# A hybrid encoder layer on eight cores: the first projection unit on x as loaded, and the rows' square sums from a second copy of x

## The chip, the cores and the metric

One Trainium2 chip (trn2), all eight of its cores (two dies of four). The metric is the device time of the slowest core in microseconds; the median of the runs shown is 640.91 us.

## What is computed

One layer of an encoder for two independent sequences, a prompt of 1024 tokens and a sample of 512, both with 1024 channels, each with its own 256 memory tokens, all in fp32:

```
h = RMSNorm(x);  dq, dk, dv, gq, gk, gv = split(h @ w_in)
d_out = RMSNorm(softmax(dq1 dk1') dv - lam * softmax(dq2 dk2') dv)     # 4 heads, rotary on the first 16 of 64 dims
g_out = softmax(gq gk') gv                                             # 8 heads on 2 key heads, head norms, 2D rotary
x += [d_out | g_out] @ w_out
x += cross attention of RMSNorm(x) to RMSNorm(mem)                     # 4 heads of 256
x += (silu(a) * b) @ w_down,  [a|b] = DWConv3(RMSNorm(x) @ w_up)
y = RMSNorm(x)
```

RMSNorm divides each token's row by sqrt(mean of its squares + 1e-6) and multiplies by a gain per channel. The gain can be put into the weights (w * gain), and the division can be done on the product's rows, so that x itself goes into the matmul as it was loaded; the kernel does both.

## The kernel before

Each core owns a window of 206 tokens of one sequence (five cores the prompt, three the sample) and holds it with a token on either side as 208 columns, in two tiles of 128 and 80 rows (`Q_TILES`, tiles 8 and 9, called Q0 and Q1 here). The keys and values of the whole sequence are computed on every core: 1024 tokens, eight tiles of 128 (tiles 0 to 7). All x arrives turned, with channels on the partitions: `x_raw` [128, 8, 128] holds the eight 128-channel pieces of one tile of tokens, in a ring of three; `xq_raw` holds the window.

The input projection is done in six units of 384 columns of w_in. Units 0 to 3 are the heads of the differential attention: 128 columns of queries, which only the two window tiles need, and 256 of keys and values, which only the eight key tiles need. A projection of a tile (`proj`, L749) is an accumulation over eight channel pieces k. To keep fp32 accuracy on the fast fp32r format, each fp32 operand is split into a rounded high part and the rest (`_hi`, `_lo`) and each product is three matmuls: hi*hi (L770), hi*lo (L771), lo*hi (L772). The splits cost work elsewhere: ScalarE (ACT) copies x to `xk_hi` (L1110), VectorE (DVE) subtracts to make `xk_lo` (L1383); the weights of a piece of two k (`w_raw`, four pieces per unit) get their gain and rounding on GpSimd (POOL, L594) or ACT (L1128), and `wq_lo`, `wkv_lo` on DVE (L1374).

The row scales: ACT squares the turned tile into `x_sq` (L1119), DVE adds the eight pieces up (`part_sum`, L1391), PE sums over the partitions by a matmul with ones (L866, step `x_sum`, put in the middle of the tile's projection), DVE makes the mean (L1396), POOL takes it to the power -1/2 (`rstd`, L601), and only then can ACT scale the projection out of PSUM into `nat` (L1184). There are two PSUM banks for projections: the projection of a tile waits until `nat` of the tile two before it is written. After `nat`, POOL applies the rotation (`rope`, L614 to L622) and splits the values (L636, L640), PE transposes the queries or keys (step `qk`, L857), and ACT and DVE split the turned keys (L1151, L1152, L1454). `nat` has three buffers.

The order of every engine comes from one list, STEPS, made by `attention_steps` (L101); each engine walks it and does its own part, and SP issues all DMAs in that order on one queue. In unit 0 the tiles come in the order 0, 1, Q0, Q1, 2, ..., 7, in unit 1 and later Q0, Q1, 0, ..., 7. In unit 0 the step list loads, splits and squares tiles ahead of their projection, and from tile 3 on it also brings in the four weight pieces of unit 1. In unit 1 the first score blocks of the attention join, and from there on the list alternates projections, scores, softmax and mixing. After the units come the memory's keys and values, w_out, cross attention, and the feed-forward part; their weights come in 108 blocks of up to 512 KB.

Of the kernel before, what the change touches and what calls it, by code (L numbers as in the profile page):

```python
# [100 lines left out]
def attention_steps():  # L101

    steps, unturned, unroped = [], [], []
    for i in range(W_PIECES):
# [170 lines left out]
def build(nc, a):  # L275
    with ExitStack() as ctx:
# [152 lines left out]

        def squares_source(t):  # L430

            if t in Q_TILES:
                q0, r = QT[t - NK]
                return xq_raw[:, :, q0:q0 + r]
            return x_raw[:, RAW_TILES[t] % X_RAWS, :, :]

# [1362 lines left out]
```

## Time and profile before

| what | value |
|---|---|
| runs | 640.52, 640.91, 645.13 us (median 640.91) |
| profiled execution | span 639.9 us on its slowest core (core 5) |
| spans of its eight cores | 635.0 to 639.9 us, mean granted clock 0.967 to 0.975 |
| PE busy | 584.2 us (91%), 4718 matmuls |
| DVE, ACT, POOL busy | 440.7 (69%), 353.2 (55%), 241.1 us (38%) |
| DMA | 76.04 MB, mean 119 GB/s |
| the chain that ended last, by engine | PE 70%, DVE 8%, issue 7%, POOL 7%, ACT 5%, DMA 2% |

The page gives the span of the profiled execution, from its first to its last instruction, and no further time for it; the median of the runs is 1.0 us above that span. A fp32 matmul shows as two matmul records in the trace. "Granted clock" is the share of full speed that TensorE was given in a stretch: 1.0 is 2.4 GHz, 0.5 is 1.2 GHz.

### The profile page before, as it was taken

Reading aid. Unit: us, or ns where it says so; the run is one execution under the profiler, and the core shown is the slowest. Engines: PE = TensorE matmul, PEld = TensorE weight load, DVE = VectorE, ACT = ScalarE, POOL = GpSimd, SP = SyncE. Lnnn points to the kernel's source line nnn. Section 1 sums busy time; section 2 is a strip of 40 time slices with the busy share of each in tenths; the row PEclk is TensorE's granted clock in tenths of the full one; section 3 lists DMA queues with packets and bytes.
Section 4 is the critical chain, followed back from the end, with each engine's and each line's share of the span. In section 5 each row is a group of like instructions: output and inputs, shape, how many; then the busy total and the mean of one; then the engine's idle time right before and its main releaser. Section 6 shows DMA issues by size and latency. Waiting matters only on the chain.

```text
span 639.9 us, 14848 instructions; the slowest of 8 cores (635.0 to 639.9 us)
## 1 busy us (share of the span) xinstructions
PE 584.2 (91%) x4718; PEld 556.1 (87%) x4718; DVE 440.7 (69%) x826; ACT 353.2 (55%) x806; POOL 241.1 (38%) x486
## 2 busy tenths in 40 slices
PE   2887999999999888889999999999999999999994
PEld 1776889878888788779999898999999999999994
DVE  4887665573673672888877575657699999995441
ACT  4573536454447572757766474537466666665440
POOL 3567576675583782362111102610122323320000
PEclk9998799999999986989999999999999999999997
DMA  8544012001020132332243354335366656658531
GB/s 240 151 141 139 26 35 66 26 26 52 26 75 2 31 130 89 100 99 70 97 153 100 99 174 135 124 111 179 121 198 202 202 198 200 203 170 237 183 89 54
DMA packets 25339, 76.04 MB, mean 119 GB/s; under 512 B 3632, under 2 KB 6704, under 8 KB 25136
## 3 DMA queue, kind: packets, MB, share of 16 engines
q1 hardware_dynamic: 25264, 75.09, 37.5%
q8 instruction: 40, 0.66, 0.4%
q14 instruction: 35, 0.29, 0.2%
HBM read 74.24 MB, written 0.84 MB: 117 GB/s over the span
## 4 chain that ended last, share of the span: by engine, by line
PE 70%; DVE 8%; issue 7%; POOL 7%; ACT 5%; DMA 2%; DVEq 0%; POOLq 0%; ACTq 0%; SPq 0%
PE bank L743 10%; PE bank L745 9%; PE bank L744 9%; PE bank L770 5%; PE bank L771 5%; PE bank L772 5%; PE ps_s L743 5%; PE ps_s L744 5%; PE ps_s L745 4%; PE turned L884 2%; PE ps_o L911 2%; PE ps_s L788 2%; DVE wkv_lo L1374 1%; PE ps_s L787 1%; PE ps_m L911 1%
## 5 line engine op out<-in xcount | busy, mean ns | idle before, releaser
L1488 DVE TENSOR_TENSOR blk_lo<-blk_raw,blk_hi 128x1024 fp32r<-128x1024 f32 (+1 forms) x104 | 125.9, 1213 | 28.5 <-ACT blk_hi L1160 28.4
L1160 ACT CAST blk_hi<-blk_raw 128x1024 fp32r<-128x1024 f32 (+1 forms) x108 | 110.4, 1024 | 33.6 <-PE bank L745 31.1
L770 PE MATMUL bank<-wkv_hi,xk_hi 128*128 128x256 f32 x320 | 98.7, 308 | 18.8 <-DVE xk_lo L1383 11.5
L771 PE MATMUL bank<-wkv_lo,xk_hi 128*128 128x256 f32 x320 | 93.9, 294 | 0.0
L772 PE MATMUL bank<-wkv_hi,xk_lo 128*128 128x256 f32 x320 | 93.9, 293 | 0.0
L770 PEld LDWEIGHTS bank<-wkv_hi,xk_hi 128*128 128x128 f32 x320 | 64.7, 202 | 24.1 <-issue 24.1
L771 PEld LDWEIGHTS bank<-wkv_lo,xk_hi 128*128 128x128 f32 x320 | 65.0, 203 | 0.0
L772 PEld LDWEIGHTS bank<-wkv_hi,xk_lo 128*128 128x128 f32 x320 | 64.8, 202 | 0.0
L732 POOL TENSOR_TENSOR gated<-conv 128x206 f32<-128x206 f32 x22 | 32.1, 1461 | 86.5 <-DVE conv L1672 74.5
L745 PE MATMUL bank<-h_hi,blk_lo 128*128 128x208 f32 x224 | 61.6, 275 | 0.0
L744 PE MATMUL bank<-h_lo,blk_hi 128*128 128x208 f32 x224 | 61.6, 275 | 0.0
L743 PE MATMUL bank<-h_hi,blk_hi 128*128 128x208 f32 x224 | 61.4, 274 | 0.0
L1214 ACT ACTIVATE prob<-ps_s,neg_max 128x1024 f32<-128x1024 f32 (+1 forms) x32 | 35.7, 1116 | 40.0 <-DVE neg_max L1518 40.0
L696 POOL TENSOR_SCALAR prob<-prob,inv 128x1024 f32<-128x1024 f32 (+1 forms) x24 | 27.7, 1153 | 71.0 <-DVE inv L1464 71.0
L1184 ACT ACTIVATE nat<-bank,rstd 128x256 f32<-128x256 f32 (+2 forms) x50 | 22.5, 449 | 57.4 <-PE turned L857 33.0
L1454 DVE TENSOR_TENSOR key_lo<-turned,key_hi 64x128 fp32r<-64x128 f32 x80 | 23.0, 287 | 45.2 <-ACT key_hi L1152 44.5
L745 PE MATMUL ps_s<-h_hi,blk_lo 128*128 128x208 f32 x192 | 52.8, 275 | 0.0
L744 PE MATMUL ps_s<-h_lo,blk_hi 128*128 128x208 f32 x192 | 52.8, 275 | 0.0
L743 PE MATMUL ps_s<-h_hi,blk_hi 128*128 128x208 f32 x192 | 52.5, 273 | 0.0
L743 PE MATMUL bank<-g_hi,blk_hi 128*128 128x206 f32 x176 | 48.6, 276 | 0.1
L745 PE MATMUL bank<-g_hi,blk_lo 128*128 128x206 f32 x176 | 48.5, 275 | 0.0
L744 PE MATMUL bank<-g_lo,blk_hi 128*128 128x206 f32 x176 | 48.2, 274 | 0.0
(267 smaller groups left out, 1958.6 us busy)
## 6 DMA issues: line engine op xcount, KB each, us to landing
blk_raw<-in_blocks SPq DMA_DIRECT2D x100, 512.0 KB, 4.1
w_raw<-in_w_in_units SPq DMA_DIRECT2D x22, 384.0 KB, 3.2
x_raw<-in_x_turned SPq DMA_DIRECT2D x8, 512.0 KB, 6.8
blk_raw<-in_blocks SPq DMA_DIRECT2D x8, 384.0 KB, 3.3
x_raw<-in_mem_turned SPq DMA_DIRECT2D x2, 512.0 KB, 5.1
mem_raw<-in_mem_turned SPq DMA_DIRECT2D x1, 1024.0 KB, 4.8
xq_raw<-in_window_turned SPq DMA_DIRECT2D x1, 832.0 KB, 10.8
x<-in_window_turned SPq DMA_DIRECT2D x1, 832.0 KB, 6.6
```

The lines of the kernel that those rows point to most:

```text
L696: nc.gpsimd.tensor_scalar(prob[0:r, n % PROBS, :], prob[0:r, n % PROBS, :], inv[0:r, n % STATS:n % STATS + 1], 1.0, ALU.mult, ALU.mult).th ...
L732: nc.gpsimd.tensor_tensor(gated[:, i % 2, 0:OWN], conv[:, c, 0:OWN], conv[:, c + 1, 0:OWN], ALU.mult).then_inc(gate_done, 1)
L743: nc.tensor.matmul(out, l_hi, r_hi, start=first, stop=False)
L744: nc.tensor.matmul(out, l_hi, r_lo, start=False, stop=False)
L745: ins = nc.tensor.matmul(out, l_lo, r_hi, start=False, stop=last)
L770: nc.tensor.matmul(out, x[0][:, k, :], w_hi[:, k, :], start=k == 0, stop=False)
L771: nc.tensor.matmul(out, x[0][:, k, :], w_lo[:, k, :], start=False, stop=False)
L772: ins = nc.tensor.matmul(out, x[1][:, k, :], w_hi[:, k, :], start=False, stop=k == KT - 1)
L1160: nc.scalar.copy(blk_hi[:, b % RING, 0:k, :], blk_raw[:, b % RAWS, 0:k, :]).then_inc(blk_hi_done, 1)
L1214: nc.scalar.activation(prob[0:r, n % PROBS, :], ps_s[0:r, :], ACT.Exp, bias=neg_max[0:r, c:c + 1], accum_out=row_sum[0:r, c:c + 1]).then_i ...
L1454: ins = nc.vector.tensor_tensor(key_lo[rows, slot, tok], bank[rows, 0:P], f32(key_hi[u % 2][rows, m, tok]), ALU.subtract)
L1488: nc.vector.tensor_tensor(blk_lo[:, b % RING, 0:k, :], blk_raw[:, b % RAWS, 0:k, :], f32(blk_hi[:, b % RING, 0:k, :]), ALU.subtract).then_ ...
```

## The change

In unit 0 the three fp32r matmuls per product become one plain fp32 matmul on the loaded `x_raw` (or `xq_raw`) and on weights with their gain in fp32 (`wq_first`, `wkv_first`, in the same place as the rounded ones). So unit 0 needs no `_lo` of its weights and no split x; x is still split for units 1 to 5, but later, in the step list beside the tile's own projection. The square sums now come from a second copy of x, loaded with tokens on the partitions (`x_rows`, a ring of two): one ACT instruction squares a row and adds it up (`accum_out`), and POOL makes the mean and the power. The reduction on DVE, its mean and the matmul with ones are gone for all twelve tiles (ten of x, two of the memory). On SP each tile now has two loads; the one of x waits for the split and the projection of the tile three before, the one of the rows for the squares of the row tile two before.

```diff
@@ attention_steps
-    for i in range(W_PIECES):
-        steps += [("w_hi", 0, i), ("w_lo", 0, i)]
-        if i == 0:
-            steps.append(("x", 0))
-    steps += [("x_square", 0), ("x", 1), ("x_square", 1)]
+    steps += [("w_hi", 0, 0), ("x_load", 0), *(("w_hi", 0, i) for i in range(1, W_PIECES))]
+    steps += [("rows_load", 0), ("x_load", 1), ("rows_load", 1), ("x_square", 0)]
...
-    split = [0, 1, Q_TILES[0], *range(2, NK), NK + 2, NK + 3]
-    ahead = {s: [("x", t) for t in split[s + 2:s + 3]] + [("x_square", t) for t in order[s + 2:s + 3] if t < NK + 2] for s in range(NK + 2)}
+    def ahead(place):
+        loads = [("x_load", t) for t in order[place + 2:place + 3] if t < NK + 1] + [("rows_load", t) for t in order[place + 2:place + 3]]
+        return loads + [("x_square", t) for t in order[place + 1:place + 2] if t < NK + 2] + [("x", t) for t in order[place:place + 1] if t != Q_TILES[1]]
@@ project, and the loop over unit 1
-            steps.append(("proj_begin", t))
-            steps.append(("x_sum", t))
             steps.extend(("w_hi", 1, i) for i, s in enumerate(w_slots[0][0]) if s == place)
-            steps.extend(ahead[place])
+            steps.extend(ahead(place))
...
-            if u == 1 and 2 <= slot < 2 + MEM_TILES:
-                steps.append(("x_sum", NK + slot))
@@ tiles in SBUF
-        x_sq = at("x_sq", [P, KT, P], F32, 194.75)
-        part_sum = at("part_sum", [P, SUMS, P], F32, 137.5)
+        x_rows = at("x_rows", [P, X_ROWS, D], F32, 194.75)
+        wq_first, wkv_first = at("wq_first", [P, KT, P], F32, 77), at("wkv_first", [P, KT, 2 * P], F32, 85)
@@ SP
             def w_piece(u, i):
                 n = u * W_PIECES + i
-                if u:
-                    sp.wait_ge(w_split, n - 3 if n < W_PIECES + 2 else n - 1)
+                if n >= W_PIECES + 2:
+                    sp.wait_ge(w_split, n - W_PIECES - 1)
+                elif n >= W_PIECES:
+                    sp.wait_ge((w_hi_done, w_hi_act)[n - W_PIECES], 1)
...
                     sp.wait_ge(x_split, split_no(before) + 1)
-                    sp.wait_ge(squared, X_SUMS["x_sum", before] + 1)
+                    sp.wait_ge(proj_done, PROJ["proj", 0, before] + 1)
...
+            def rows_tile(t):
+                n = X_SQUARES["x_square", t]
+                if n >= X_ROWS:
+                    sp.wait_ge(squared, n - X_ROWS + 1)
...
+                sp.dma_start(x_rows[0:rows_of(t), n % X_ROWS, :], src).then_inc(rows_in[n % X_ROWS], 16)
@@ POOL, rows_rstd
+                pool.wait_ge(squared, n + 1)
+                nc.gpsimd.tensor_scalar(mean_sq[0:r, t:t + 1], mean_sq[0:r, t:t + 1], 1.0 / D, EPS, ALU.mult, ALU.add).then_inc(mean_done, 1)
                 pool.wait_ge(mean_done, n + 1)
@@ PE, proj
                 if u == 0:
...
+                    for k in range(KT):
+                        if t == unit_tiles(0)[0] and k % 2 == 0:
+                            pe.wait_ge((w_hi_done, w_hi_act)[k // 2 % 2], k // 4 + 1)
+                        if t in Q_TILES:
+                            ins = nc.tensor.matmul(ps[n % 2][0:r, 0:P], xq_raw[:, k, QT[t - NK][0]:QT[t - NK][0] + r], wq_first[:, k, :], start=k == 0, stop=k == KT - 1)
+                        else:
+                            ins = nc.tensor.matmul(ps[n % 2][:, 0:2 * P], x_raw[:, RAW_TILES[t] % X_RAWS, k, :], wkv_first[:, k, :], start=k == 0, stop=k == KT - 1)
+                    ins.then_inc(proj_done, 1)
+                    return
...
-                elif kind == "x_sum":
...
-                    nc.tensor.matmul((ps_m, ps_o)[n % 2][0:r, 0:1], part_sum[:, n % SUMS, 0:r], ones[:, 0:1], start=True, stop=True).then_inc(summed, 1)
@@ ACT, square_x
-                if n:
-                    act.wait_ge(added, n)
-                nc.scalar.activation(x_sq[:, :, 0:r], squares_source(t), ACT.Square).then_inc(squared, 1)
+                act.wait_ge(rows_in[n % X_ROWS], 16 * (n // X_ROWS + 1))
+                rows = x_rows[0:r, n % X_ROWS, :]
+                nc.scalar.activation(rows, rows, ACT.Square, accum_out=mean_sq[0:r, t:t + 1]).then_inc(squared, 1)
@@ DVE
-                nc.vector.tensor_reduce(part_sum[:, n % SUMS, 0:r], x_sq[:, :, 0:r].rearrange("p k c -> p c k"), AX.X, ALU.add).then_inc(added, 1)
...
-                nc.vector.tensor_scalar(mean_sq[0:r, t:t + 1], (ps_m, ps_o)[n % 2][0:r, 0:1], 1.0 / D, EPS, ALU.mult, ALU.add).then_inc(mean_done, 1)
@@ own_inputs
+        "x_rows": keys.reshape(NK, P, D), "window_rows": window, "mem_rows": mem.reshape(MEM_TILES, P, D),
```

Not shown are the renamed slices of the step walkers and two name lists. Two places in the order matter below.

On SP, around the nine small loads (lambdas, head gains, rotary tables of the GQA heads) that come with tile 2. Before:

```order
L541 DMA sub_gain<-in_diff_subln_g 128x1
L542 DMA head_gain<-in_gqa_q_norm_g 128x64
L543 DMA head_gain<-in_gqa_k_norm_g 128x64
L544 DMA axial_cos<-in_axial_cos 128x640
L545 DMA axial_sin<-in_axial_sin 128x640
L523 DMA x_raw<-in_x_turned 128x1024 [waits x_split,x_squared] x3
L513 DMA w_raw<-in_w_in_units 128x768 [waits w_split]
```

and now, from the fifth of the nine on (L515 is the load of an x tile, L529 that of its rows, L506 a weight piece of unit 1):

```order
L547 DMA sub_gain<-in_diff_subln_g 128x1
L548 DMA head_gain<-in_gqa_q_norm_g 128x64
L549 DMA head_gain<-in_gqa_k_norm_g 128x64
L550 DMA axial_cos<-in_axial_cos 128x640
L551 DMA axial_sin<-in_axial_sin 128x640
L515 DMA x_raw<-in_x_turned 128x1024 [waits x_split,proj_done]
L529 DMA x_rows<-in_x_rows 128x1024 [waits x_squared]
L515 DMA x_raw<-in_x_turned 128x1024 [waits x_split,proj_done]
L529 DMA x_rows<-in_x_rows 128x1024 [waits x_squared]
L506 DMA w_raw<-in_w_in_units 128x768 [waits w_hi_done]
```

Before, the loads of the first three key tiles and of the window were all issued ahead of the small ones. Now the loads of the rows of Q0, Q1 and tile 2 each wait for squares and stand ahead of the small ones, and the load of tile 3 (the first L515 here) stands behind them.

On ACT, from the first square on. Before:

```order
L1119 ACTIVATE x_sq<-x_raw 128x1024
L1110 CAST xk_hi<-x_raw 128x1024
L1119 ACTIVATE x_sq<-x_raw 128x1024
L1106 CAST xq_hi<-xq_raw 128x1664
L1119 ACTIVATE x_sq<-xq_raw 128x1024
L1184 ACTIVATE nat<-bank,rstd 128x256
L1110 CAST xk_hi<-x_raw 128x1024
L1119 ACTIVATE x_sq<-xq_raw 128x8x80
L1184 ACTIVATE nat<-bank,rstd 128x256
```

and now (L1128 squares and sums rows, L1122 and L1118 are the copies to `xk_hi` and `xq_hi`, L1193 is `nat`):

```order
L1128 ACTIVATE x_rows,mean_sq<-x_rows 128x1024 x2
L1122 CAST xk_hi<-x_raw 128x1024
L1193 ACTIVATE nat<-bank,rstd 128x256
L1128 ACTIVATE x_rows,mean_sq<-x_rows 128x1024
L1122 CAST xk_hi<-x_raw 128x1024
L1193 ACTIVATE nat<-bank,rstd 128x256
L1128 ACTIVATE x_rows,mean_sq<-x_rows 80x1024
L1118 CAST xq_hi<-xq_raw 128x1664
L1193 ACTIVATE nat<-bank,rstd 128x128
```

The square of the next tile and the split copy of the tile itself now both stand directly ahead of each `nat`; before, the copies ran one or two tiles further ahead.

## Rows read from the trace of the kernel before

**Rows 1.** The page, part 2: granted clock, 40 slices of 16 us
```profile
PEclk9998799999999986989999999999999999999997
```

**Rows 2.** Windows of core 5: PE, PEld, DVE, ACT, POOL busy; clock, DMA share, GB/s
```profile
5.00:10.00 5.00, 0.00 (x0) 0.00 (x0) 1.42 (x5) 2.44 (x3) 1.63 (x4) 1.00 1.01 308
...
45.00:50.00 5.00, 3.45 (x27) 3.24 (x27) 4.89 (x10) 2.62 (x5) 3.83 (x10) 1.00 0.09 11
...
55.00:60.00 5.00, 4.77 (x39) 4.35 (x37) 4.00 (x8) 1.40 (x5) 3.83 (x12) 1.00 0.65 184
...
65.00:70.00 5.00, 4.56 (x33) 4.30 (x32) 1.79 (x5) 3.96 (x13) 2.65 (x11) 0.52 0.27 82
70.00:75.00 5.00, 5.00 (x29) 4.29 (x28) 3.96 (x5) 2.95 (x9) 2.92 (x11) 0.80 0.00 0
```

**Rows 3.** Who waited for whom, 0 to 115 us: us in total, times, longest
```profile
ACT nat L1184 <- POOL rstd L601: 18.3, 8, 3.5
```

**Rows 4.** Timeline of PE; in brackets idle time and releaser
```profile
32.17 0.36 PE L770 MATMUL bank<-wkv_hi,xk_hi 128*128 128x256 f32 x1 [1.52 <-ACT nat L1184]
...
36.68 0.36 PE L770 MATMUL bank<-wkv_hi,xk_hi 128*128 128x256 f32 x1 [1.08 <-ACT nat L1184]
...
61.25 0.30 PE L770 MATMUL bank<-wq_hi,xq_hi 128*128 128x128 f32 x1 [1.48 <-ACT nat L1184]
...
66.06 0.36 PE L770 MATMUL bank<-wq_hi,xq_hi 128*80 128x128 f32 x1 [0.44 <-ACT nat L1184]
...
73.50 0.27 PE L857 MATMUL turned<-ident,nat 128*128 128x128 f32 x1
```

**Rows 5.** Groups of instructions, 0 to 110 us: busy us, mean ns, idle
```profile
L1391 DVE TENSOR_REDUCE part_sum<-x_sq 128x128 f32<-128x1024 f32 x11 | 21.3, 1936 | 1.6 <-ACT x_sq L1119 1.1 <-DVE lam L1417 0.3
L1374 DVE SCALAR_TENSOR_TENSOR wkv_lo<-w_raw,gains,wkv_hi 128x256 fp32r<-128x256 f32 x20 | 12.4, 619 | 0.0
L1119 ACT ACTIVATE x_sq<-x_raw 128x1024 f32<-128x1024 f32 x10 | 10.5, 1055 | 3.0 <-DVE part_sum L1391 2.9
L1383 DVE TENSOR_TENSOR xk_lo<-x_raw,xk_hi 128x1024 fp32r<-128x1024 f32 x8 | 9.8, 1226 | 2.8 <-ACT xk_hi L1110 2.6
L594 POOL TENSOR_SCALAR wkv_hi<-w_raw,gains 128x256 fp32r<-128x256 f32 x18 | 9.7, 538 | 0.0
...
L1110 ACT CAST xk_hi<-x_raw 128x1024 fp32r<-128x1024 f32 x8 | 8.4, 1047 | 0.1
...
L1152 ACT CAST key_hi<-turned 64x128 fp32r<-64x128 f32 x30 | 7.8, 261 | 0.3
...
L1184 ACT ACTIVATE nat<-bank,rstd 128x256 f32<-128x256 f32 x16 | 7.6, 472 | 24.0 <-POOL rstd L601 16.5 <-PE turned L857 7.4
...
L866 PE MATMUL ps_m<-ones,part_sum 128*128 128x1 f32 x12 | 2.1, 248 | 2.8 <-DVE part_sum L1391 2.8
...
L1214 ACT ACTIVATION_READ_ACCUMULATOR prob<-ps_s,neg_max 128x1 f32 x2 | 0.4, 192 | 0.0
```

**Rows 6.** Timeline of PE around the one fp32 matmul of 256 columns (L869)
```profile
96.23 0.60 PE L869 MATMUL ps_m<-mem_row,ones 128*128 128x256 f32 x2
96.48 0.47 PE L770 MATMUL bank<-wkv_hi,xk_hi 128*128 128x256 f32 x1
96.78 0.28 PE L771 MATMUL bank<-wkv_lo,xk_hi 128*128 128x256 f32 x1
96.90 0.29 PE L772 MATMUL bank<-wkv_hi,xk_lo 128*128 128x256 f32 x1
```

**Rows 7.** Timeline of ACT, waiting for the last weight piece
```profile
11.87 0.40 ACT L1128 ACTIVATE wq_hi<-w_raw_first,gains 128x128 fp32r<-128x128 f32 x1 [0.60 <-DMA w_raw_first<-in_w_in_units]
```

**Rows 8.** Timeline of the DMA issues, the first small one and the next tile
```profile
7.44 0.69 SPq L540 DMA_DIRECT2D lam_in<-in_lambda_q  x1
...
14.70 15.49 SPq L523 DMA_DIRECT2D x_raw<-in_x_turned  x3
```

**Rows 9.** The x tiles of 512 KB, 0 to 110 us
```profile
DMA to landing us min/median/max: 3.7/5.6/11.4
```

More of the change, by code:

```diff
@@ L263 @@
 W_HI = {(by, s[1], s[2]): n for by in (False, True) for n, s in enumerate([s for s in STEPS if s[0] == "w_hi" and scalar_rounds(s[1], s[2]) == by])}
-RAW_TILES = {s[1]: n for n, s in enumerate([s for s in STEPS if s[0] == "x" and s[1] not in Q_TILES])}
-X_RAWS, SUMS = 3, 4
+RAW_TILES = {s[1]: n for n, s in enumerate([s for s in STEPS if s[0] == "x_load" and s[1] not in Q_TILES])}
+X_RAWS, X_ROWS = 3, 2
 def score_owner(n):
@@ L392, in build @@
         w_hi_done, w_hi_act, w_split = sem("w_hi_done"), sem("w_hi_by_act"), sem("w_split")
-        x_hi_done, x_split, squared, added, summed = (sem(n) for n in ("x_hi_done", "x_split", "x_squared", "x_added", "x_summed"))
+        x_hi_done, x_split, squared = (sem(n) for n in ("x_hi_done", "x_split", "x_squared"))
         mean_done, rstd_done = sem("mean_done"), sem("rstd_done")
@@ L424, in build @@
         all_exps = 4 * DIFF_HEADS + 2 * GQA_HEADS
-        splits = [s[1] for s in STEPS if s[0] == "x" and s[1] < Q_TILES[1]]
+        splits = [s[1] for s in STEPS if s[0] == "x"]
         def split_no(t):
             return splits.index(Q_TILES[0] if t in Q_TILES else t)
[L430 to L435, printed above, removed]
         def raw_piece(u, i):
@@ L463, in w_slices @@
         def w_slices(u):
+            if u == 0:
+                return ((slice(0, P), wq_first, None), (slice(P, UNIT_COLS), wkv_first, None))
             kv = 1 if u == GQA_Q_UNIT else u % 2
@@ L535, in _ @@
                         sp.dma_start(xq_raw[:, :, :], a["window_turned"]).then_inc(xq_in, 16)
-                    elif t:
+                    else:
                         x_tile(t)
+                elif kind == "rows_load":
+                    t, = what
+                    rows_tile(t)
+                    if t == 1:
+                        sp.dma_start(rope_cos[:, :, :], a["rope_cos"]).then_inc(rope_in, 16)
+                        sp.dma_start(rope_sin[:, :, :], a["rope_sin"]).then_inc(rope_in, 16)
                     if t == 2:
@@ L545, in _ @@
                         sp.dma_start(axial_sin[:, :, :], a["axial_sin"]).then_inc(axial_in, 16)
-                elif kind == "w_hi" and what[0]:
+                elif kind == "w_hi":
                     w_piece(*what)
@@ L765, in proj @@
                     width = cols.stop - cols.start
-                    for k in parts:
+                    for k in range(KT):
                         if first and part == 0 and k % 2 == 0:
-                            pe.wait_ge(w_split, u * W_PIECES + k // 2 + 1)
+                            pe.wait_ge(w_split, (u - 1) * W_PIECES + k // 2 + 1)
                         out = ps[n % 2][0:r, col:col + width]
@@ L773, in proj @@
                     col += width
-                if parts[-1] == KT - 1:
-                    ins.then_inc(proj_done, 1)
+                ins.then_inc(proj_done, 1)
             def score(n):
@@ L846, in _ @@
             for kind, *what in STEPS:
-                if kind == "proj_begin":
-                    proj(0, what[0], range(KT // 2))
-                elif kind == "proj":
-                    proj(*what, range(KT // 2 if what[0] == 0 else 0, KT))
+                if kind == "proj":
+                    proj(*what)
                 elif kind == "qk":
@@ L858, in _ @@
                     ins.then_inc(turned, 1)
-                elif kind == "x_sum":
-                    t, = what
-                    n, r = X_SUMS["x_sum", t], rows_of(t)
-                    pe.wait_ge(added, n + 1)
-                    if n >= 2:
-                        pe.wait_ge(mean_done, n - 1)
-                    nc.tensor.matmul((ps_m, ps_o)[n % 2][0:r, 0:1], part_sum[:, n % SUMS, 0:r], ones[:, 0:1], start=True, stop=True).then_inc(summed, 1)
                 elif kind == "mem_row":
```

53 lines of the change are left out of this document (22 added, 31 removed).

## The prediction

> **What bounds the kernel now.** I read four views. First the granted clock over the whole span [rows 1]: full but for a few slices, two of them among the first five. Then windows of 5 us on the slowest core [rows 2]: from 70 us on PE is busy 5.00 of 5, so what comes after is PE's, and a shift of its start goes through to the end. Before that, at 45 to 50 us, PE is busy 3.45 of 5 and DVE 4.89: unit 0 is not PE's. Third the waits of the first 115 us [rows 3]: ACT's scaling out of PSUM (`nat`) waits 18.3 us in eight stretches for POOL's `rstd`, the end of the chain square, reduction, matmul with ones, mean, power. Last, PE's own timeline [rows 4]: tile 2 starts at 32.17, tile 3 at 36.68, unit 1's Q0 at 61.25, each after a wait for the `nat` two tiles back. From 32.17 to 61.25 are six tiles, 4.85 us each. Unit 1's Q1 starts at 66.06, again after a `nat` (that of tile 7), and its first key tile is done at 73.50, where its transposition starts. Between 65 and 72 the clock is half [0.52 and 0.80 in rows 2]. So the question is when unit 1's Q1 can start, and at which clock.
>
> **What is removed.** DVE loses a reduction of 1.94 us per tile and, at the start, the low parts of unit 0's weights, 8 x 0.62 and 8 of half the columns [rows 5]; the chain behind `rstd` shrinks from five engines' steps to two. PE loses twelve sums (0.25 us of busy time a record [rows 5], some 0.3 us each); the two of the memory lie in unit 1, where PE is full, and are 0.6 us of gain. In unit 0 the others lie in slack.
>
> **What is added on PE.** The one fp32 matmul of 256 columns and one fp32r matmul fill 96.23 to 96.78; fp32r matmuls follow each other by 0.12 (96.78 to 96.90) [rows 6]; so fp32 takes 0.43 us, three fp32r 0.36. A key tile takes 8 x 0.43 + 0.1 for the transposition = 3.55 us instead of 24 x 0.12 = 2.9. The bounds: 8 x 0.60 = 4.8 if its two records overlapped with nothing, and 8 x 0.24 = 1.9 if a record cost what an fp32r one does. I take 3.55, the row of the same shape. It lies inside the tile's period as I find it below, so it costs nothing here; if the clock is at half, 7 us, it does.
>
> The Trainium skill (FP8 and Floating Point Precision, TensorE Precision Notes) has true fp32 as four passes against one for the reduced format. By that a tile would be 8 x 4 x 0.12 = 3.85 us instead of 3.45; the trace has 3.6 fp32r matmuls' time, a little better than the rule. It changes only the rival in which PE sets the pace.
>
> **What is added on ACT.** The square takes 1.06 us as before plus a read of the accumulator, 0.19 [rows 5]; 1.25. Per key tile ACT has 1.25 + 1.05 (copy) + 0.47 (`nat`) + 4 x 0.26 (keys) = 3.8 us. POOL had 3.83 us of work in a window with one tile and one weight piece [55 to 60 in rows 2]; a mean of one column joins, bounded by 0.1 and by the 0.55 or so that one-column work takes; 4.1 to 4.4. Neither exceeds the period below.
>
> **What is added on the DMA queue.** 5.0 MB of rows. At a busy share of 1.01 the queue moves 0.308 MB/us [rows 2], and by 11.87 us the fourth weight piece had landed [rows 7], which with tile 0 makes 2.10 MB; I let the further bytes land in their order at that rate. Rows of 0 at 13.6, tile 1 at 15.3, rows of 1 at 17.0, the small tables 17.5, the window 20.2, rows of Q0 21.9, rows of Q1 23. PE starts earlier than now, as no split of x stands before it, but that is not what decides; ACT is: squares of Q0 21.9 to 23.2, copy of tile 1 24.2, its `nat` 24.7; squares of Q1, the window's copy (1664 columns, about 1.6 us), `nat` of Q0 27.9. Tile 2 needs that one and starts at 28.0, against 32.17 now.
>
> Then SP. The rows of tile 2 wait for the squares of Q0 (23.2), and behind them stand the nine small loads and only then tile 3. Those nine take SP from 7.44 to 14.70, 7.3 us [rows 8]; with an emptier queue I take 6, near nine times the 0.69 of the first; the bounds are 7.3 and half of it. So tile 3 is issued at about 29.6. An x tile lands 3.7 us after issue at best [rows 9]: 33.3. Tile 3 starts at 33.3 instead of 36.68; of 4.2 us won, 0.8 are given back.
>
> From there the period is the largest of five: PE 3.55; ACT 3.8; POOL 4.4; the queue, 1.05 MB per tile and 1.44 with a weight piece, 3.4 and 4.7; and a loop over two tiles: load of tile t, then its rows (3.7 + 1.7), squares 1.25, copy of the tile before 1.05, its subtraction 1.23 [rows 5], handovers some 0.4, and only then SP may load tile t+2: 9.3, or 4.65 a tile. I take 4.7. Tile 7 starts at 33.3 + 4 x 4.7 = 52.1. Its own end, 55.7, is not the last: rows 7 land at 53.8, and ACT still has squares 55.1, copy 6, `nat` 6 56.6, keys 57.6, copy 7 58.7, `nat` 7 59.1. The last weight piece of unit 1 gets there at the same time (queue 55.1, POOL 2 x 0.54 and two narrower, DVE 2 x 0.62 and two narrower, about 59.1, then 0.4 of Q0). Unit 1's Q1 starts at 59.4 against 66.06: 6.7 us.
>
> The Trainium skill (DMA: Bandwidth & Descriptors, Specifications) gives about 358 GB/s per core as what HBM allows; by that the queue would take 4.0 us a tile and the loop 4.5, and Q1 would start about 1 us earlier. The 0.308 above is what a full queue of this kernel moved, so I keep to it.
>
> **The clock.** From Q1's start to the end of the first key tile now takes 7.44 us, mostly at 1.2 GHz; at 2.4 GHz it would be 24 x 0.075 (128 columns; an estimate between 0.06, half the time of 256, and 0.12) + 24 x 0.12 = 4.7. Ahead of the fall PE stood idle 1.48 us and then once more within Q0 [61.25 in rows 4]. With the change the pause within Q0 is shorter, but the pauses of about 1 us per tile stay. I see no reason for a sure answer and take the middle: 1.4 of 2.7 us.
>
> **The sum.** 6.7 + 1.4 + 0.6 = 8.7 us earlier. 639.9 - 8.7 = 631.2 for the span; the median of the runs is 1.0 above the span, which I keep: 632.2 us.
>
> **The rivals.**
> 1. PE or ACT sets the pace (gain larger). If loads come as fast as needed, period 3.8, tile 7 starts at 48.5, Q1 at about 55.8: 10.3 + 2.7 + 0.6 = 13.6, 627 us. For it: most landings could be the undisturbed 3.7. Against it: the loop above needs none slower and already gives 4.65. Chance 0.1.
> 2. The load loop or SP's queue takes part of it back. With the median landing of 5.6 instead of 3.7 [rows 9] the loop is 11.2, the period 5.6, tile 3 1 us later: Q1 at 64.0; 2.1 + 0.6 + up to 1.4, 637 to 638. The same comes out if fp32 matmuls took 0.60. For it: up to twice the bytes on a queue that is already 0.65 busy in a window of unit 0 [rows 2]. Against: the 5.6 holds tiles issued three at a time. Chance 0.32.
> 3. The same loop, slower than before. Place: SP, where the load of tile t+2 stands behind a wait for the split of tile t-1, which stands behind the rows. If rows land 9 us after the tile's issue (the worst of rows 9 is 11.4), the loop is 13, the period 6.5; Q1 at 68.5, 2.4 later, clock as now: 643. It decides from a period of 6.1 on; slower by over 1% from 7.3. Chance 0.08.
>
> The forecast has 0.5. By less than 1% (6.4 us) a measurement of this kernel can't be told from no change; its runs lie 640.5 to 645.1. Of the forecast's cases most lie below 634.5, as does rival 1; rival 2 is within 1%, rival 3 mostly. Faster 0.58, same 0.37, slower 0.05. The range, from rival 1 to the upper end of rival 2 and part of 3: 627 to 641.
>
> **What would show it.** Right: tile 2 starts near 28 and tile 3 near 33, after a wait for its load and not for `nat`; the fp32 matmuls follow by 0.43; `nat` waits for `rstd` no more; the key tiles come every 4.7 us, waiting for x loads; unit 1's Q1 starts near 59.4. Wrong: a DVE or POOL wait in that place; a period above 5.5; or a shift at 110 us that is not there at the end.

## The result and the profile after

The changed kernel is slower: 650.41 us (median of four runs, 649.2 to 652.16) against 641.96; ratio 1.0121, 95% interval 1.008 to 1.0162. The forecast was 632.2, its range 627 to 641. In some executions the cores of one die show a lower clock and the time is some per cent longer: the times below are medians of all executions of a kernel, the ratios leave those out, and the trace of e11 is of such a one (its other die, cores 0 to 3, starts tile 3 at 41.5 us).

The page of the changed kernel (span 650.5 us, core 4), parts 1, 2 and 4:

```profile
PE 589.0 (91%) x4614; PEld 554.7 (85%) x4614; DVE 409.4 (63%) x786; ACT 354.7 (55%) x818; POOL 248.3 (38%) x498
...
PEclk9958799999999986889999998999999999999997
...
PE 70%; POOL 7%; issue 6%; DMA 6%; DVE 5%; ACT 4%; SPq 2%; POOLq 0%; DVEq 0%; ACTq 0%
```

DVE has 31 us less to do, as the diff says, and DMA, 2% of the chain before, is 6%. The granted clock falls to 5 tenths in the third slice (32.5 to 48.8 us), where [rows 1] have 9. There PE's timeline on core 4 (start, duration, idle before and its releaser) has this:

```profile
28.77 3.69 PE L777 MATMUL bank<-wkv_first,x_raw 128*128 128x256 f32 x16 [0.71 <-ACT nat L1193]
32.30 0.27 PE L877 MATMUL turned<-ident,nat 128*128 128x128 f32 x1
44.55 5.51 PE L777 MATMUL bank<-wkv_first,x_raw 128*128 128x256 f32 x16 [11.98 <-DMA x_raw<-in_x_turned]
...
59.77 4.46 PE L777 MATMUL bank<-wkv_first,x_raw 128*128 128x256 f32 x16 [0.34 <-DMA x_raw<-in_x_turned]
66.05 4.33 PE L777 MATMUL bank<-wkv_first,x_raw 128*128 128x256 f32 x16 [1.68 <-DMA x_raw<-in_x_turned]
73.82 0.30 PE L793 MATMUL bank<-wq_hi,xq_hi 128*128 128x128 f32 x1 [1.38 <-DVE wkv_lo L1383]
```

Tile 2 starts at 28.77 (32.17 in [rows 4]) and takes 3.53 to its transposition. Then PE stands for 12 us and tile 3 starts at 44.55, where [rows 4] have 36.68. In the order of its issues (SP's timeline), tile 3's load stands behind the nine small loads:

```profile
24.51 0.33 SPq L529 DMA_DIRECT2D x_rows<-in_x_rows  x1
24.89 0.43 SPq L546 DMA_DIRECT2D lam_in<-in_lambda_q  x1
...
28.68 0.43 SPq L551 DMA_DIRECT2D axial_sin<-in_axial_sin  x1
29.27 3.87 SPq L515 DMA_DIRECT2D x_raw<-in_x_turned  x1
```

SP is done with the nine in 4.2 us (24.89 to 29.11), and issues tile 3 at 29.27, within 0.4 us of the forecast. It is the queue that is slow. The DMA view of 22 to 48 us (queue part; then KB and us from issue to landing):

```profile
DMA packets 2288, 4.34 MB, mean 167 GB/s; under 512 B 1156, under 2 KB 1156, under 8 KB 2285
...
axial_sin<-in_axial_sin SPq DMA_DIRECT2D x1, 320.0 KB, 14.2
lam_in<-in_lambda_q SPq DMA_DIRECT2D x2, 32.0 KB, 4.4
...
head_gain<-in_gqa_k_norm_g SPq DMA_DIRECT2D x1, 32.0 KB, 12.3
```

and windows of 2.5 us (engines' busy times, clock, DMA share, GB/s):

```profile
27.50:30.00 2.50, 1.79 (x12) 1.45 (x11) 1.64 (x1) 2.47 (x7) 2.27 (x4) 1.00 0.17 42
30.00:32.50 2.50, 2.50 (x13) 1.97 (x11) 0.74 (x3) 1.77 (x7) 1.98 (x8) 1.00 0.13 23
32.50:35.00 2.50, 0.07 (x1) 0.00 (x0) 0.58 (x2) 0.17 (x1) 1.26 (x5) 0.92 0.28 31
...
40.00:42.50 2.50, 0.00 (x0) 0.00 (x0) 0.00 (x0) 0.00 (x0) 0.00 (x0) 0.50 0.85 297
```

From 27.5 to 35 us the queue moves 23 to 42 GB/s with its engines 0.13 to 0.28 busy; the seven loads that are spread over 128 partitions in pieces of 256 bytes (six) or 4 bytes (`sub_gain`) are in it. Afterwards it fills up (165 GB/s from 35 us, 297 from 40) and works off the tables, tile 3, its rows and tile 4, while no engine does anything, and the clock is at half. Tile 3 lands 15.1 us after its issue. Of these, 5.7 pass before the queue is fast again. In the other 9.4 it moves some 2.5 MB, an estimate from the windows, and the tables and tile 3 are 1.2 of that: they share the queue with the loads behind them.

All runs below are read at three places of PE's timeline, as medians over the eight cores of one traced execution: the start of tile 3, the start of unit 1's second tile (Q1, the forecast's milestone), and the column sum of `mem_row` in unit 1, which [rows 6] show at 96.23 on one core. The last column is the ratio to the kernel before in the same session with its interval. Up to tile 2 the changed kernel, e1 to e3, e7 to e9, e11 and e12 are nearly alike, and their medians for its start lie between 28.1 and 29.2, so a microsecond between two rows says nothing.

| kernel | tile 3 | Q1 | mem_row | time | ratio |
|---|---|---|---|---|---|
| before | 37.2 | 66.6 | 96.3 | 641.96 | 1 |
| changed | 44.3 | 74.9 | 104.3 | 650.41 | 1.0121 (1.008 to 1.0162) |
| e1 nine small loads last | 32.2 | 62.6 | 92.1 | 639.08 | 0.997 (0.9933 to 1.0008) |
| e2 seven of them last | 34.1 | 65.3 | 93.6 | 643.48 | 1.0005 (0.9975 to 1.0035) |
| e3 two tables last | 39.8 | 70.8 | 99.5 | 645.62 | 1.0058 (1.0032 to 1.0085) |
| e4 fp32 matmuls alone | 36.0 | 69.5 | 99.0 | 646.49 | 1.0062 (1.0039 to 1.0085) |
| e5 before, nine last | 37.3 | 65.4 | 96.2 | 642.20 | 1.0004 (0.998 to 1.0029) |
| e6 nine on ACT's queue, first | 39.5 | 69.5 | 98.4 | 647.42 | 1.0101 (1.0053 to 1.015) |
| e7 seven issued twice | 48.4 | 78.9 | 107.7 | 655.50 | 1.0205 (1.016 to 1.0249) |
| e8 e1, weights behind the root | 32.5 | 66.9 | 96.0 | 644.87 | 1.0033 (1.0007 to 1.006) |
| e9 e1, weights a tile earlier | 32.5 | 62.2 | 89.9 | 639.86 | 0.9944 (0.9905 to 0.9982) |
| e10 row sums alone, nine last | 43.0 | 69.5 | 96.7 | 644.51 | 1.0012 (0.998 to 1.0043) |
| e11 the seven's bytes once more | 41.6 | 72.8 | 102.6 | 653.33 | 1.0135 (1.0031 to 1.0238) |
| e12 nine one tile later | 32.8 | 73.1 | 102.3 | 656.33 | 1.0177 (1.0098 to 1.0255) |

### The profile page after: what moved, and what is told of

Read it like the earlier page. It is cut to its first block, busy times and chain, and to the rows that moved or that the text cites. A ratio compares the mean times of both kernels' runs of the same rounds, so it can differ in the third digit from the quotient of the medians.

```text
span 650.5 us, 14593 instructions; the slowest of 8 cores (637.3 to 650.5 us)
## 1 busy us (share of the span) xinstructions
PE 589.0 (91%) x4614; PEld 554.7 (85%) x4614; DVE 409.4 (63%) x786; ACT 354.7 (55%) x818; POOL 248.3 (38%) x498
## 4 chain that ended last, share of the span: by engine, by line
PE 70%; POOL 7%; issue 6%; DMA 6%; DVE 5%; ACT 4%; SPq 2%; POOLq 0%; DVEq 0%; ACTq 0%
PE bank L751 10%; PE bank L753 9%; PE bank L752 9%; PE bank L793 5%; PE ps_s L751 5%; PE ps_s L753 5%; PE bank L794 5%; PE ps_s L752 5%; PE bank L795 5%; DMA w_raw<-in_w_in_units 3%; PE turned L896 2%; PE ps_o L923 2%; DMA x_rows<-in_x_rows 2%; PE ps_s L810 2%; PE ps_s L809 1%
## 5 line engine op out<-in xcount | busy, mean ns | idle before, releaser
L1484 DVE TENSOR_TENSOR blk_lo<-blk_raw,blk_hi 128x1024 fp32r<-128x1024 f32 (+1 forms) x104 | 125.1, 1206 | 28.2 <-ACT blk_hi L1169 28.1
L793 PE MATMUL bank<-wkv_hi,xk_hi 128*128 128x256 f32 x256 | 76.8, 300 | 0.0
L795 PE MATMUL bank<-wkv_hi,xk_lo 128*128 128x256 f32 x256 | 73.6, 288 | 0.0
L794 PE MATMUL bank<-wkv_lo,xk_hi 128*128 128x256 f32 x256 | 73.6, 287 | 0.0
L740 POOL TENSOR_TENSOR gated<-conv 128x206 f32<-128x206 f32 x22 | 34.3, 1560 | 84.2 <-DVE conv L1664 72.2
L777 PE MATMUL bank<-wkv_first,x_raw 128*128 128x256 f32 x128 | 37.0, 455 | 25.8 <-DMA x_raw<-in_x_turned 15.1
L1223 ACT ACTIVATE prob<-ps_s,neg_max 128x1024 f32<-128x1024 f32 (+1 forms) x32 | 35.7, 1116 | 40.6 <-DVE neg_max L1510 40.6
L777 PEld LDWEIGHTS bank<-wkv_first,x_raw 128*128 128x128 f32 x128 | 28.9, 232 | 33.0 <-issue 28.1
L704 POOL TENSOR_SCALAR prob<-prob,inv 128x1024 f32<-128x1024 f32 (+1 forms) x24 | 27.1, 1131 | 70.8 <-DVE inv L1460 70.8
L793 PEld LDWEIGHTS bank<-wkv_hi,xk_hi 128*128 128x128 f32 x256 | 50.3, 196 | 3.9 <-issue 3.9
L1450 DVE TENSOR_TENSOR key_lo<-turned,key_hi 64x128 fp32r<-64x128 f32 x80 | 23.0, 287 | 44.3 <-ACT key_hi L1161 43.4
L794 PEld LDWEIGHTS bank<-wkv_lo,xk_hi 128*128 128x128 f32 x256 | 50.3, 197 | 0.0
L795 PEld LDWEIGHTS bank<-wkv_hi,xk_lo 128*128 128x128 f32 x256 | 50.2, 196 | 0.0
L751 PE MATMUL bank<-g_hi,blk_hi 128*128 128x206 f32 x176 | 48.8, 277 | 0.0
L723 POOL TENSOR_TENSOR sub_rstd<-sub_ms,neg_half 128x1 f32<-128x1 f32 (+1 forms) x6 | 3.2, 550 | 119.2 <-DVE sub_ms L1565 119.2
```

What stands on the lines that cost most here:

```text
L704: nc.gpsimd.tensor_scalar(prob[0:r, n % PROBS, :], prob[0:r, n % PROBS, :], inv[0:r, n % STATS:n % STATS + 1], 1.0, ALU.mult, ALU.mult).th ...
L740: nc.gpsimd.tensor_tensor(gated[:, i % 2, 0:OWN], conv[:, c, 0:OWN], conv[:, c + 1, 0:OWN], ALU.mult).then_inc(gate_done, 1)
L751: nc.tensor.matmul(out, l_hi, r_hi, start=first, stop=False)
L777: ins = nc.tensor.matmul(ps[n % 2][:, 0:2 * P], x_raw[:, RAW_TILES[t] % X_RAWS, k, :], wkv_first[:, k, :], start=k == 0, stop=k == KT - 1)
L793: nc.tensor.matmul(out, x[0][:, k, :], w_hi[:, k, :], start=k == 0, stop=False)
L794: nc.tensor.matmul(out, x[0][:, k, :], w_lo[:, k, :], start=False, stop=False)
```

## The experiments

**e1, the nine small loads last** (and, so that nothing waits for them, the arithmetic of lambda moved into unit 1).

```diff
-                    if t == 2:
+                    if t == NK + 3:
                         for i, name in enumerate(("lambda_q1", "lambda_k1", "lambda_q2", "lambda_k2")):
```

> The changed kernel with its nine small loads (four lambda vectors, sub_gain, two head_gain rows, the two axial tables) issued after the last rows load instead of after the rows of tile 2, and the lambda arithmetic of VectorE and ScalarE moved from the first unit to the second. Theory (the small loads drain slowly and stand ahead of tile 3's x on the one queue): tile 3 starts at 32 to 35 us on every core instead of 37.6 to 44.6, the first piece of unit 1 starts 8 to 10 us earlier, the time is 640 to 643 us. Rival (bytes: the rows copies double what the queue must move, and tile 3 waits for bandwidth): tile 3 starts less than 3 us earlier and the time stays within 2 us of the changed kernel's 650.

Measured: tile 3 at 32.2, Q1 12.3 us earlier than in the changed kernel, 639.08 us: what the theory said, and somewhat more. The rival is out. PE on core 4:

```profile
27.90 3.69 PE L777 MATMUL bank<-wkv_first,x_raw 128*128 128x256 f32 x16 [1.08 <-ACT nat L1193]
31.42 0.27 PE L877 MATMUL turned<-ident,nat 128*128 128x128 f32 x1
31.53 3.62 PE L777 MATMUL bank<-wkv_first,x_raw 128*128 128x256 f32 x16
...
39.15 3.69 PE L777 MATMUL bank<-wkv_first,x_raw 128*128 128x256 f32 x16 [0.32 <-DMA x_raw<-in_x_turned]
```

Tile 3 follows tile 2 without a pause, with the same double load of x and rows on the queue. So the rows' bytes were not what held it. Part of the gain is that SP comes to the load earlier, at 23.77 instead of 29.27 us on core 4. Issued at 29.27 and landed after e1's median of 4.5 us it would have been there at 33.8; tile 3 starts at 31.53 in e1 and at 44.55 in the changed kernel, so some 2 of these 13 us are SP's and the rest the queue's.

**e2 and e3, only the seven in small pieces last, or only the two tables.** The edit is e1's, with the other two (or seven) left at `t == 2`; e3 needs no other change.

> As the run before, but the two axial tables (0.66 MB) stay behind the rows of tile 2; only the seven broadcasts of 256-byte and 4-byte pieces (0.19 MB) are issued last. Theory in its form 'the number of small pieces costs, not their bytes': tile 3 starts at 34 to 37 us, most of the gain of moving all nine, time 641 to 645. Rival (bytes): 0.66 MB at 0.31 MB per us still cost 2.1 us and the broadcasts 0.6 us, so tile 3 starts at most 1 us earlier than in the changed kernel, time 649 to 651.

> The complement: only the two axial tables are issued last, the seven broadcasts stay ahead of tile 3's x. Theory (pieces): tile 3 starts 2 to 3 us earlier than in the changed kernel (36 to 42 us) and the time is 646 to 649. Rival (bytes): this gives nearly all that moving the nine gives.

Without the seven (0.20 MB; 0.19 in the expectations) tile 3 comes 10.2 us earlier, without the tables (0.66 MB) 4.5; both together bring 12.1. e3 was expected to give 2 to 3 us and gave more. Seen from e1, where neither stands ahead, tile 3 comes 1.9 us later with the tables alone (e2) and 7.6 us later with the seven alone (e3), which have less than a third of the bytes. The queue of core 4 in e2, for which the changed kernel has 42 GB/s above:

```profile
27.50:30.00 2.50, 2.04 (x10) 1.84 (x11) 2.38 (x3) 2.19 (x7) 2.27 (x3) 1.00 1.08 251
```

Of e1's gain against the changed kernel (1.5% by the ratios) e2 has 1.2, e3 0.6.

**e7 and e11, more in front of tile 3.** e7 issues the seven again, into unused memory; e11 adds the same bytes once more in 128 pieces of 1.5 KB.

```diff
+ for i, name in enumerate(("lambda_q1", "lambda_k1", "lambda_q2", "lambda_k2", "gqa_q_norm_g", "gqa_k_norm_g")):
+     sp.dma_start(again[:, i, :], a[name][0].partition_broadcast(P)).then_inc(again_in, 16)
+ sp.dma_start(again_gain[:, 0:1], a["diff_subln_g"][0].rearrange("(p a) -> p a", a=1)).then_inc(again_in, 16)
```
```diff
+ sp.dma_start(again[:, :, :], a["blocks"][0][:, 0:3, :]).then_inc(again_in, 16)
```

> The changed kernel with the seven small-piece loads issued a second time, into unused memory, right behind the first seven: another 896 pieces, 0.19 MB. Moving the seven away and keeping the axial tables took tile 3 from 44.3 to 34.1 us; moving the axial tables alone to 39.8. Theory (the pieces drain one after another at some 8 to 11 ns each over the 16 engines, ahead of tile 3's x): tile 3 starts 7 to 10 us later still, at 51 to 55 us, and the time is 656 to 661. Rival (the first access to these small tensors is what is slow, or the stall has another cause): less than 3 us later, time 650 to 653.

> The changed kernel with 0.19 MB more behind the seven small-piece loads, the same bytes as these seven, but in one load of 128 pieces of 1.5 KB (into unused memory). The seven issued a second time had moved tile 3 by 4.1 us in the median of the cores (44.3 to 48.4) and the time by 5. Theory (the number and kind of pieces cost, not bytes): 0.19 MB at 0.3 MB per us are 0.6 us, tile 3 starts at 44 to 46 us, time 649.5 to 652. Rival (anything more ahead of tile 3 costs in this way): tile 3 at 47.5 or later, time 654 or more.

e7: tile 3 another 4.1 us later in the median, the time 655.5; between the two expectations, with the theory's sign. The cores differ widely, from 42.4 to 54.1. Core 2 of e7, PE and then two windows:

```profile
54.06 5.86 PE L781 MATMUL bank<-wkv_first,x_raw 128*128 128x256 f32 x16 [20.00 <-DMA x_raw<-in_x_turned]
```
```profile
32.50:37.50 5.00, 1.55 (x8) 1.08 (x6) 0.58 (x2) 0.75 (x3) 1.64 (x7) 1.00 0.09 19
37.50:42.50 5.00, 0.00 (x0) 0.00 (x0) 0.00 (x0) 0.00 (x0) 0.00 (x0) 0.55 0.10 25
```

Ten microseconds at 19 to 25 GB/s, engines 0.1 busy. In e11 tile 3 is not later at all (41.6 against 44.3), but the cores of one run lie further apart than these differences, and e11's time, 653.33 with an interval as wide as 1.0031 to 1.0238, tells nothing. The queues are clearer. From 37.5 to 40 us they move 154 to 356 GB/s on the eight cores of the changed kernel and 272 to 335 in e11; in e7 five of the eight are still at 14 to 64. So it is the small pieces, not the bytes. The Trainium skill (DMA: Bandwidth & Descriptors, Why small descriptors are slow) counts 27% overhead for a piece of 256 bytes. Here the queue falls from 297 GB/s to 19 to 42, so the measured cost is many times that, and the measurement decides.

**e6, the nine on another queue,** issued by ACT ahead of all else: the lines of SP become `act.dma_start` at the head of ACT's program.

> The changed kernel with the nine small loads issued by ScalarE into a queue of its own at its very start, ahead of everything it does; the rest as in the changed kernel. Theory in its form 'what counts is the order in one queue': tile 3 starts at 31 to 34 us, as when they are issued last, and the time is 638 to 643; ScalarE's 4 us of issuing may cost the first tile up to 2 us. Rival (the small pieces hold the DMA engines themselves, whatever the queue): the first tiles' loads land some 5 to 8 us later, the whole first unit shifts, and the time is 645 or more.

The rival is right, with 647.42 us. From 7.5 to 17.5 us on core 4 the changed kernel (first two rows) and e6 (last two):

```profile
7.50:12.50 5.00, 2.51 (x5) 1.67 (x6) 0.00 (x0) 2.99 (x6) 1.89 (x5) 1.00 1.04 310
12.50:17.50 5.00, 5.00 (x13) 3.92 (x13) 0.00 (x0) 2.79 (x7) 0.75 (x2) 1.00 0.95 310
```
```profile
7.50:12.50 5.00, 0.97 (x2) 0.84 (x3) 0.00 (x0) 0.00 (x0) 1.63 (x4) 1.00 0.67 178
12.50:17.50 5.00, 1.15 (x4) 0.45 (x2) 0.00 (x0) 2.77 (x5) 1.04 (x3) 1.00 0.61 161
```

and by queue in these ten microseconds (packets, MB, share of 16 engines), q1 being SP's and q10 ACT's, again the changed kernel first:

```profile
q1 hardware_dynamic: 1141, 3.10, 99.1%
```
```profile
q1 hardware_dynamic: 542, 1.60, 59.4%
q10 hardware_dynamic: 544, 0.09, 4.8%
```

The x and weight loads on SP's queue go at half the rate (1.60 MB instead of 3.10) while ACT's queue holds small pieces; the first unit starts late as a whole (tile 2 at 31.3 to 38.7) and then runs undisturbed, tiles 2 to 4 following each other by 3.6 us. The Trainium skill (DMA: Bandwidth & Descriptors, Issuing engines are not separate DMA queues) says that all issuers' loads share the same sixteen engines; the trace agrees.

**e5, the kernel before with the nine last,** and **e12, the changed kernel with the nine one tile later** (`t == 3`, lambda as in e1).

> The kernel before with its nine small loads issued last, as in the first run. In the kernel before they are issued at about 14 us, drain from 17 to 21.5 us and stand ahead of loads that are early anyway. Theory (they cost only what stands late behind them): tile 3 starts at 37.2 us in the median of the cores as before, within 0.7, and the time stays at 640 to 644. Rival (small loads cost time wherever they stand, by holding the sixteen DMA engines): tile 3 starts 2 us or more earlier, the time falls by 2 us or more.

> The changed kernel with the nine small loads one tile later, behind the rows of tile 3 and ahead of tile 4's x (the lambda arithmetic in unit 1, as in the first run). Theory (they stall whichever urgent x load stands behind them): tile 3 starts at 32 to 33 us, and the pause of 5 to 12 us now stands ahead of tile 4, which starts at 42 to 48 instead of 36; the second tile of unit 1 at 70 to 74, time 645 to 650. Rival (tile 3's stall was special to the start of the queue, where the window's loads are still under way): no pause above 3 us, time 638 to 642.

e5: tile 3 at 37.3 and the time unchanged, 642.20 against 642.30 (Q1 comes 1.2 us earlier, `mem_row` does not): no cost there (they are issued from 7.44 to 14.70 [rows 8], not at 14 as I had written). On some cores the queue gets as slow there as in the changed kernel. Core 2 of the kernel before has

```profile
19.00:21.00 2.00, 2.00 (x10) 2.00 (x11) 1.87 (x2) 2.00 (x2) 0.00 (x0) 1.00 0.05 11
```

which is 11 GB/s, but PE is busy all the while. The small loads are harmless where what stands behind them is early. e12: tile 3 is on time and the pause has moved to tile 4. Core 1:

```profile
33.59 3.62 PE L777 MATMUL bank<-wkv_first,x_raw 128*128 128x256 f32 x16
...
45.13 6.71 PE L777 MATMUL bank<-wkv_first,x_raw 128*128 128x256 f32 x16 [7.86 <-DMA x_raw<-in_x_turned]
```

Tile 4 starts at 44.2 to 50.9, 46.1 in the median (35.7 in e1), Q1 at 73.1, as expected; the time, 656.33 where the kernel before had 644.43, is above the 650 that I had allowed. Any urgent load behind them is hit.

**e4, the fp32 matmuls alone:** the kernel before with `wq_first`, `wkv_first`, no low weights in unit 0, and the sums as they were.

> The kernel before with the first half of the change alone: the first unit's projections in one fp32 matmul per piece on the loaded x, no low weight halves there, while the square sums stay as before (square, reduce over k, column sum on TensorE, no row copies, small loads where they were). My theory of the sum: the 1.94 us reduce and the 1.23 us subtraction bind VectorE at some 3.3 us per tile and the column sum stands in TensorE's order, so tiles come every 4 to 4.7 us, tile 3 starts at 31 to 34, unit 1 starts 5 to 9 us earlier than in the kernel before (61 to 65 us for its Q0 piece is 52 to 56), time 631 to 637. Rival (a tile's three matmuls were hidden behind ACT and VectorE anyway): the time stays at 640 to 643.

Neither: slower than before, by 0.6% (646.49), and tile 3 starts at 36.0. The x buffer now has to stay until the projection has read it, and the 1.94 us reduce is still there. Waits of ACT and of SP (L528 is its wait for the projection before it loads an x tile) on core 2, 30 to 68 us, and a window of the busiest ten:

```profile
ACT xk_hi L1133 <- DMA x_raw<-in_x_turned: 9.3, 3, 4.4
ACT nat L1207 <- POOL rstd L608: 5.2, 3, 2.1
SPq L528 <- PE bank L776: 15.4, 3, 8.0
```
```profile
50.00:60.00 10.00, 6.77 (x33) 5.10 (x31) 9.44 (x18) 4.90 (x10) 7.01 (x19) 1.00 0.51 144
```

SP waits for the projection before it may reload x, and ACT for the load. PE is 6.8 of 10 busy, DVE 9.4: fewer passes on PE buy nothing while DVE and the reload of x set the pace. My theory had DVE's work in it and left out the buffer.

**e10, the row sums alone:** e1 with three matmuls per product again, x split one tile ahead.

> The second half of the change alone, with the small loads last: square sums from the row copies, but the first unit's projections in three matmuls of split x and split weights as before (low weight halves in the first unit again, x split one tile ahead). Expected: TensorE's three-matmul tile (4.35 us in the kernel before from one key tile to the next where nothing waits) becomes the pace, the 1.94 us reduce is gone from VectorE; tile 3 at 35 to 37.5, the second tile of unit 1 at 63 to 66 us (66.6 before, 62.6 with both halves), time 638 to 642. Together with the fp32 projection alone (69.5 us, 646) this says that neither half carries the gain alone. Rival (the row copies' bytes, 5.4 MB more on the queue, slow the front): the second tile of unit 1 at 68 or later, time 644 or more.

Tile 3 comes at 43.0, Q1 at 69.5, the time is 644.51: by its numbers the rival, though the bytes are only part of the reason. Core 2, waits of PE from 0 to 75 us, and one instruction of ACT:

```profile
PE bank L777 <- DVE xk_lo L1376: 19.6, 6, 11.6
PE bank L777 <- DVE xq_lo L1373: 6.9, 1, 6.9
```
```profile
23.81 1.06 ACT L1112 ACTIVATE x_rows<-x_rows 128x1024 f32<-128x1024 f32 x1 [4.81 <-DMA x_rows<-in_window_rows]
```

The 11.6 is the wait for the first tile, 12.3 in the kernel before. The long one behind it is the 6.9 for the split of the window. I had put the split one tile ahead, behind the next tile's square, and that square waits 4.8 us for its rows to land. So this run mixes a late split with late rows, and leaves open what row sums alone would bring with the split in time. That the fp32 matmuls need no split is a part of the change's worth, but no run here prices it.

**e8 and e9, the end of unit 0,** both on e1. e8 puts unit 1's weight steps behind the next tile's square, e9 puts them one tile earlier.

```diff
-            steps.extend(("w_hi", 1, i) for i, s in enumerate(w_slots[0][0]) if s == place)
             steps.extend(ahead(place))
+            steps.extend(("w_hi", 1, i) for i, s in enumerate(w_slots[0][0]) if s == place)
```
```diff
-    w_slots = {0: ((5, 6, 7, 8), (5, 6, 7, 8)), GQA_UNIT: ((1, 2, 6, 8), (3, 6, 8, 9))}
+    w_slots = {0: ((4, 5, 6, 7), (4, 5, 6, 7)), GQA_UNIT: ((1, 2, 6, 8), (3, 6, 8, 9))}
```

> The first run's kernel (small loads last) with the rounding of the second unit's weights behind the next tile's square and root instead of ahead of it, in the order that GpSimd, ScalarE and SyncE follow. There GpSimd takes 5.5 us a tile in the last three tiles and ScalarE waited 3.35 us for the root of the last tile. Theory: the two weight pieces of 1.7 us (GpSimd) leave the path of the tiles, tile 7 ends 1 to 3 us earlier, the second tile of unit 1 starts at 59.5 to 61.5 us in the median (62.6), and the time is 636 to 638. Rival (the weights are then late instead: unit 1's first projection waits for its low halves): the same start, time 638 to 641.

> The first run's kernel (small loads last) with the second unit's four weight pieces loaded, rounded and subtracted one tile earlier in the first unit (places 4 to 7 instead of 5 to 8 of its ten tiles), the order within a tile unchanged. In that run the second tile of unit 1 started 10.9 us after tile 7, with a 1.5 us wait for low weight halves; moving the weights later in a tile (the run before) made it 13.2. Theory (the last weight pieces are the path from tile 7 to unit 1): the gap falls to 8.5 to 9.5 us, tiles 2 to 4 come up to 1.5 us later, the second tile of unit 1 starts at 61 to 62 us instead of 62.6, time 637 to 639. Rival (GpSimd and VectorE are full in every tile, so the work only moves): start at 62.5 to 64, time 639 to 641.

e8 is worse than theory and rival: Q1 at 66.9, 4.3 us later than in e1, the time 644.87. Waits of PE on core 5, 44 to 72 us, of e8 and then of e9:

```profile
PE turned L877 <- POOL nat L630: 6.1, 3, 3.2
PE bank L793 <- DVE wkv_lo L1383: 2.1, 1, 2.1
```
```profile
PE turned L877 <- POOL nat L630: 2.3, 2, 1.8
PE bank L777 <- DMA x_raw<-in_x_turned: 1.7, 2, 1.0
```

In e9 the wait for the low weight halves is gone; the way from tile 7 to Q1 is about 9 us (10.8 in e1), tile 7 starts about 1.5 later, Q1 at 62.2, just past the expected 61 to 62 and within a microsecond of e1's 62.6, and `mem_row` is reached 6.4 us before the kernel before. Its time, 639.86 against 643.55, lies in the rival's 639 to 641; ratio 0.9944: the one version whose interval is below 1.

## Why the prediction was wrong

**Right.** Tile 2 at 28.0: 28.4 to 30.8 measured. fp32 matmuls by 0.43, a key tile of 3.55: 3.53. `nat` hardly waits for `rstd` any more: 2.6 us of core 4's first 115 against 18.3 [rows 3]. Key tiles every 4.7 us, waiting for x loads: with the small loads out of the way, in e1, they come every 4.9 (32.2 to 51.8), and on all cores PE waits there for `x_raw`, longest 0.4 to 2.6 us. SP issues tile 3 at 29.6: 29.27, though by two errors that cancel, as the rows ahead of them went out at 24.51 and not at 23.2, and each small issue took 0.43 and not 0.69 [rows 8]. The loss at `mem_row` reaches the end: +8.0 there, +8.45 in the time.

**The step that failed:** "An x tile lands 3.7 us after issue at best [rows 9]: 33.3." It took 15.1 on core 4, and tile 3 came at 37.6 to 45.8. I had charged the nine small loads with SP's time alone: nothing for their bytes (0.85 MB, 2.8 us at the 0.308 MB/us above), and nothing for the time that the small pieces hold the queue, which makes tile 3 7.6 us later by e3 against e1. [rows 9] had 3.7/5.6/11.4, and I took the least of the three for a load that is the first behind nine others. e1, e2, e3, e7 and e12 show the cause: without them tile 3 starts at 32.2, a microsecond before the forecast. The moved order is what did it: in the kernel before the same loads drained when nothing urgent stood behind (e5). Of the 18.2 us between forecast and measurement e1 takes back 11.3; the rest is in what follows.

**A second step, smaller:** tile 7 to Q1, 7.3 us in the forecast, is 10.8 in e1; its tiles come as forecast (tile 7 at about 52), its Q1 at 62.6 instead of 59.4. On seven of the eight cores PE waits in Q0 for the last low weights, which end its wait at 60.2 in the median instead of 59.1, and what is left of Q0 takes 2.3 us instead of 0.4. Core 4 of e1, PE and the window behind the wait:

```profile
58.71 0.45 PE L793 MATMUL bank<-wq_hi,xq_hi 128*128 128x128 f32 x1 [1.47 <-DVE wkv_lo L1383]
```
```profile
58.00:60.00 2.00, 1.29 (x6) 1.32 (x6) 1.70 (x3) 1.40 (x5) 2.00 (x4) 0.50 0.14 23
```

The clock is at half there, and before Q1 PE waits for POOL once more. e9 shortens that way by some 2 us, most of which its later tiles cost.

**A third step:** "a shift of its start goes through to the end". Losses did, in full and more (e6: 2.1 us at `mem_row`, 6.5 by its ratio), gains only in part. e1 is 4.2 us early at `mem_row` and by its ratio 1.9 at the end, e9 6.4 and 3.6, e2 2.7 and nothing.

**The clock.** The gain of 1.4 after Q1 is not in e1 (Q1 to `mem_row` 29.5 us, 29.7 before) and is in e9 (27.7). The 0.6 for the memory's two sums, which lie in the same stretch, cannot be seen in e1 either. Where the first unit pauses, it is a loss, as the half clock in the windows of the changed kernel shows (tile 3 took 5.51 us instead of 3.69).

**The rivals.** Rival 2 (637 to 638) priced late landings at 5.6 us, rival 3 (643) at 9; both looked at the loop of x and rows, none at the nine small loads. The range ended at 641.

**What stays open.** Even e9, with Q1 4.4 us and `mem_row` 6.4 us earlier, is only 3.7 us faster. In e9 core 5 has a span of 631.6 and core 6 642.8. Part of it is decided in the middle. In the changed kernel's execution, core 4 (first two rows) had a lower clock than core 5 (last two) and ended 11.5 us later, where `mem_row` had them 3.5 apart:

```profile
225.00:250.00 25.00, 21.42 (x135) 19.13 (x135) 18.06 (x50) 16.70 (x69) 19.54 (x44) 0.86 0.22 61
250.00:275.00 25.00, 22.64 (x160) 22.13 (x160) 13.01 (x30) 13.01 (x41) 6.22 (x16) 0.80 0.32 114
```
```profile
225.00:250.00 25.00, 20.50 (x160) 18.55 (x159) 16.58 (x49) 14.79 (x59) 19.42 (x45) 1.00 0.40 143
250.00:275.00 25.00, 19.15 (x163) 18.24 (x162) 19.96 (x41) 20.11 (x63) 11.44 (x17) 1.00 0.27 85
```

The metric takes the worst of eight. Why one core's clock falls there and another's does not, no run here tells. Nor does one tell why a small piece costs so much: that 128 pieces of a load read the same 256 bytes, on all eight cores, may be part of it and was not tried apart.

## What to carry to other kernels

Charge a small load by the time that it holds the queue, not by its bytes or its issue: seven loads spread over the partitions in pieces of 256 bytes or less, 0.20 MB in all, made the tile behind them 7.6 us later here. When a change moves an urgent load, list everything that now stands ahead of it on the same sixteen engines, and put such loads where nothing urgent follows. Take the latency of a load from the rows with the same traffic ahead of it, not from the least of a group. And look at the queue's rate before the change: a stretch at 11 GB/s that costs nothing today is what the moved load will stand behind.

## What the runs showed of the hardware

Seven loads of 0.20 MB in 256-byte and 4-byte pieces, once or twice over, took the queue down to 11 to 42 GB/s with its engines 0.05 to 0.28 busy (297 to 310 GB/s otherwise). With the two tables on ACT's queue they halved what SP's queue moved in ten microseconds (3.10 MB to 1.60, e6). The seven made tile 3 later by 7.6 us by e3 against e1 and 10.2 by e2 against the changed kernel, a second copy of them 4.1 (e7), with 12 us between the cores of that run. The two tables, 0.66 MB in pieces of 2.5 KB, made it 1.9 us later (e2 against e1).
